# One transformer layer on eight cores: attention in rounds of two tiles around one whole turn, gate values copied out of their bank, gates beside the maxima, a load of its own for gmix

## The chip, the cores and the metric

The kernel runs on the 8 cores of one Trainium2 chip. Each core computes one half (2048 tokens) of one of four sequences and exchanges nothing with the others. The metric is the device time of the slowest core in microseconds. Engines: PE (TensorE, matmuls and transposes), DVE (VectorE), ACT (ScalarE, functions), POOL (GpSimd), SP (issues DMAs). Matmuls write to PSUM, of which a core has eight banks of 128x512 float32.

## The reference, cut to what matters

```python
h = rmsnorm(x, mix_norm_g)                       # x: (4, 4096, 1024)
q, k, v, g_attn, cb, cc, ch, g_conv = split(h @ w_in, 8)   # 512 columns each
# differential attention, 4 heads, two 64-wide score maps each, ALiBi -slope*|t-s|
probs = softmax(s1 + bias) - lam * softmax(s2 + bias)
o_attn = rmsnorm(probs @ v, subln_g) * silu(g_attn)
o_conv = cb * depthwise_conv3(cc * ch) * silu(g_conv)
x = x + concat(o_attn, o_conv) @ w_out
x = x + sigmoid(rmsnorm(x) @ w_ple_gate) * (p @ w_ple_proj)
return rmsnorm(x, final_norm_g)
```

## The kernel before, in words

Each engine works through its own list of instructions in the order in which the program issues them; where an instruction needs another engine, a wait stands in front of it (`need`), and everything behind it on that engine waits too.

*Lead-in (L344 to L500).* 32 tiles of 128 rows of x are loaded by SP into four buffers, squared and summed by ACT, turned into a factor by POOL, scaled by DVE, transposed by PE (L385) and evicted by DVE times `gmix` (L393) into HT. `norm_step(k)` issues the five stages for five successive tiles. A value tile (L447) projects v; `qk_group` (L426) projects k and q, ACT copies them out of the bank, POOL squares them, and `bound` (L413, L416) takes maxima from which the exponents' offset is made (L488 to L500). The constants (gmix, subln, convw, lamv) come by four DMAs of ACT on one semaphore, and the first eviction waits for all of it (`tkc`).

*Attention (L502 to L670, loop at the end).* 16 units (head, 512 queries) are cut into 396 tiles of 128 keys. `emit_S(i)` issues two score matmuls of 64 rows each (L545, L547) into one of two pairs of banks psS, and the exp on ACT (L565); a diagonal tile (group C) first goes through DVE, which adds the bias (L554), then through exp (L560). `emit_PV(i)` multiplies probabilities with values (L584), eight matmuls of 129 columns into three banks psA. At the end of a group DVE takes the sums out (L608, L611), at the end of a unit a chain on POOL (L634 to L656) normalises, and `part2` (L663, L666) transposes the result and multiplies it with the gate.

*Turns.* All other work of PE is cut into turns, each into the one bank psR: 16 gates of the attention (`gate_turn`), 4 groups of a short `halo_turn` and 16 convolution turns (`c_turn`, `h_turn`, `g_turn`, `b_turn`), then for each of 16 row tiles two `y_turn`, a `t_turn`, two `gate_half` and two `pp_half`. A long turn is eight matmuls of 512 columns (`mm8`, L687). In the loop each step issues the scores of tile i, the values of tile i-2, and then up to two turns if a credit, which grows by `pace` with each tile, covers their cost. Part 2 is put at the head of the turns ten tiles after the end of its unit. DVE's later work waits in a background list with due tiles (`later`, `run_bg`); `halo_turn` empties that list first. When the tiles are through, the turns that remain run one after the other over all eight banks (the tail).

The lines of the profile on which the text rests: L447 value tile, L393 eviction of the transposes, L413/L416 maxima, L545/L547 scores, L584 values, L554 diagonal bias, L560/L565 exp, L611/L608 close of a group, L663 part 2, L687 long turns, L702/L704 attention gates, L759/L761 convolution gates.

## Time and profile before

| what | value |
|---|---|
| median of three runs | 989.64 us (988.22 to 990.28) |
| the profiled execution's own time | 989.33 us |
| its span, first to last instruction, slowest core | 988.2 us |
| spans of the eight cores | 984.9 to 988.2 us |
| PE busy | 823.1 us, 83% of the span |
| ACT, DVE, POOL busy | 541.2, 467.4, 263.7 us |
| granted clock of PE, mean | 0.945 of 2.4 GHz |

An engine's busy time is the time in which an instruction of it was under way; the rest is waiting, and a wait is named by the instruction that ended it. The granted clock is the mean over a stretch of two levels, 2.4 GHz (1.00) and 1.2 GHz (0.50).

### The profile page before, as it was taken

The numbers are of one execution on the slowest core, as the hardware profiler recorded it, in microseconds if no ns is written. First come the engines' busy times: TensorE is split into PE (matmuls) and PEld (weight loads), VectorE is DVE, ScalarE is ACT, GpSimd is POOL, SyncE is SP. The second block draws the span as 40 slices with busy tenths as digits, with TensorE's granted clock in tenths as the row PEclk, the third lists the DMA queues.
The fourth block names the chain that finished last, engine by engine and source line by source line (L and its number), as shares of the span: only waits on it lengthen the run. The fifth ranks groups of instructions, "written<-read, shape, count | busy, mean of one in ns | idle before, by whom it ended". The sixth has DMA issues, their size and how long they took to land.

```text
span 988.2 us, 16906 instructions; the slowest of 8 cores (984.9 to 988.2 us)
## 1 busy us (share of the span) xinstructions
PE 823.1 (83%) x6146; PEld 431.3 (44%) x6244; DVE 467.4 (47%) x651; ACT 541.2 (55%) x643; POOL 263.7 (27%) x355
## 2 busy tenths in 40 slices
PE   1798999778758979879999888999797979898594
PEld 0454444334334444434454444554454545454242
DVE  1665544145551764462653533454326263535474
ACT  3243432254444645555565577787777758686132
POOL 2344543413340212030230302041304031212311
PEclk9999999998878989999999999999899989998898
DMA  6673310310020020001070046011100111110131
GB/s 176 177 186 126 110 44 1 52 34 1 1 43 1 2 43 1 1 13 32 1 108 1 1 93 143 1 43 44 44 19 26 43 44 43 44 43 23 43 107 65
DMA packets 13041, 50.00 MB, mean 51 GB/s; under 512 B 1824, under 2 KB 1952, under 8 KB 11680
## 3 DMA queue, kind: packets, MB, share of 16 engines
q1 hardware_dynamic: 9504, 34.61, 10.6%
q0 software_dynamic: 2880, 14.16, 9.3%
q8 instruction: 52, 0.85, 0.3%
q14 instruction: 29, 0.24, 0.1%
q10 hardware_dynamic: 576, 0.14, 0.1%
HBM read 54.67 MB, written 8.39 MB: 64 GB/s over the span
## 4 chain that ended last, share of the span: by engine, by line
PE 68%; DVE 13%; issue 8%; ACT 6%; DMA 2%; POOL 2%; DVEq 0%; ACTq 0%; POOLq 0%
PE psR L687 20%; PE psA L584 17%; PE psS L545 10%; PE psS L426 7%; PE psS L447 4%; DVE ZONE L554 3%; ACT ZONE L565 2%; ACT ZONE L560 2%; DMA MIXC<-lamv 2%; PE psR L426 2%; PE psA L687 2%; DVE ZONE L611 2%; PE psS L687 2%; DVE HT L393 1%; ACT QT L848 1%
## 5 line engine op out<-in xcount | busy, mean ns | idle before, releaser
L565 ACT ACTIVATE ZONE<-psS,bias 128x1024 bf16<-128x1024 f32 (+2 forms) x332 | 337.0, 1070 | 127.1 <-PE psS L547 120.6
L584 PE MATMUL psA<-VA,ZONE 128*128 128x129 bf16 x3034 | 258.6, 228 | 33.4 <-DVE ZONE L611 16.6
L584 PEld LDWEIGHTS psA<-VA,ZONE 128*128 128x128 bf16 x3034 | 181.9, 100 | 130.7 <-issue 126.4
L545 PE MATMUL psS<-QT,KT 64*128 64x512 bf16 (+3 forms) x396 | 152.3, 385 | 27.0 <-ACT ZONE L565 13.5
L687 PE MATMUL psR<-HT,WB 128*128 128x512 bf16 x599 | 152.5, 397 | 17.3 <-DVE KT L761 5.1
L547 PE MATMUL psS<-QT,KT 64*128 64x512 bf16 (+3 forms) x396 | 153.3, 388 | 0.0
L560 ACT ACTIVATE ZONE<-ZONE,negM 128x1024 bf16<-128x1024 f32 x64 | 73.2, 1148 | 72.7 <-DVE ZONE L554 71.9
L687 PEld LDWEIGHTS psR<-HT,WB 128*128 128x128 bf16 x640 | 61.1, 102 | 80.3 <-issue 28.5
L545 PEld LDWEIGHTS psS<-QT,KT 64*128 64x128 bf16 x396 | 36.8, 93 | 121.2 <-issue 104.5
L554 DVE SCALAR_TENSOR_TENSOR ZONE<-T_unit,psS 128x1024 f32<-128x1024 f32 x64 | 75.7, 1215 | 16.8 <-PE psS L547 16.4
L620 POOL TENSOR_TENSOR ZONE<-ZONE 128x1032 f32<-128x1032 f32 x12 | 28.9, 2405 | 122.2 <-DVE ZONE L611 122.2
L850 POOL TENSOR_SCALAR v<-ss 128x1 f32<-128x1 f32 x32 | 7.5, 236 | 198.3 <-ACT QT L848 197.9
L447 PE MATMUL psS<-WB,HT 128*128 128x512 bf16 (+2 forms) x203 | 43.4, 353 | 14.1 <-DVE HT L393 13.8
L634 POOL TENSOR_SCALAR c<-rs,neglam 128x4 f32<-128x4 f32 x16 | 4.3, 268 | 184.7 <-DVE rs L632 184.7
L438 POOL TENSOR_TENSOR MIXC<-KT 128x512 bf16<-128x512 bf16 x32 | 33.7, 1052 | 64.6 <-ACT KT L436 64.5
L436 ACT ACTIVATE KT<-psS 128x512 bf16<-128x512 f32 x25 | 14.9, 597 | 59.0 <-PE psS L426 59.0
L426 PE MATMUL psS<-HT,WB 128*128 128x512 bf16 x192 | 46.7, 379 | 0.4
L611 DVE TENSOR_TENSOR ZONE<-psA,fAB 128x387 f32<-128x387 f32 (+1 forms) x84 | 38.0, 508 | 10.4 <-PE psA L584 10.1
L393 DVE TENSOR_TENSOR HT<-psA,gmix_s 128x1024 bf16<-128x1024 bf16 x32 | 38.9, 1215 | 8.4 <-DMA MIXC<-lamv 8.4
L366 ACT ACTIVATE MIXC<-ZONE 128x1024 bf16<-128x1024 f32 x32 | 33.6, 1050 | 10.7 <-DMA ZONE<-x 10.4
L841 DVE TENSOR_TENSOR WB<-psR,WB 128x512 f32<-128x512 f32 x25 | 17.3, 690 | 46.1 <-PE psR L687 46.1
L687 PE MATMUL psR<-HT,VA 128*128 128x512 bf16 x148 | 35.5, 379 | 2.1 <-DVE VA L871 1.1
(161 smaller groups left out, 1010.5 us busy)
## 6 DMA issues: line engine op xcount, KB each, us to landing
ZONE<-x SPq DMA_DIRECT2D x32, 512.0 KB, 3.6
WB<-x SPq DMA_DIRECT2D x16, 512.0 KB, 4.1
WB<-w_in POOLq DMA_DIRECT2D x7, 1024.0 KB, 10.1
y<-KT SPq DMA_DIRECT2D x11, 512.0 KB, 2.7
y<-VA SPq DMA_DIRECT2D x5, 512.0 KB, 2.6
HT<-w_g POOLq DMA_DIRECT2D x1, 2048.0 KB, 21.2
ZONE<-w_in POOLq DMA_DIRECT2D x1, 1024.0 KB, 11.2
KT<-w_out POOLq DMA_DIRECT2D x4, 256.0 KB, 7.6
```

The source lines that it names most:

```text
L393: ev[k] = DVE.mark(DVE.eng.tensor_tensor(out=HT[:, :, t0_:t0_ + 128], in0=psT[s2].rearrange("p (c t) -> p c t", c=8), in1=gmix[:].unsqueez ...
L426: ins = PE.eng.matmul(b.ap, lhsT=WB[buf][:, c, h * 128:(h + 1) * 128], rhs=HT[:, c, tokc * 512:(tokc + 1) * 512], start=(c == 0), stop=(c ...
L438: sq_tks.setdefault(idx, []).append(POOL.mark(POOL.eng.tensor_tensor(out=SQB[slot + h], in0=dst, in1=dst, op=ALU.mult)))
L447: ins = PE.eng.matmul(b.ap[:, h0 * 128:512], lhsT=HT[:, c, tl * 128:(tl + 1) * 128], rhs=WB[0][:, c, h0 * 128:512], start=(c == 0), stop=( ...
L545: PE.eng.matmul(psS[b][:, s0 * 128:s1 * 128], lhsT=KT[0:64, h, kt * 128:(kt + 1) * 128], rhs=QT[0:64, h, q0 + s0 * 128:q0 + s1 * 128], sta ...
L547: tk_s = PE.mark(PE.eng.matmul(psS[b][:, 512 + s0 * 128:512 + s1 * 128], lhsT=KT[64:128, h, kt * 128:(kt + 1) * 128], rhs=QT[64:128, h, q0 ...
L554: tk_d = DVE.mark(DVE.eng.scalar_tensor_tensor(out=DG[g_].rearrange("p (j q) -> p j q", j=2), in0=T_unit[:, off:off + 512].unsqueeze(1).to ...
L560: tk_E[i] = ACT.mark(ACT.eng.activation(out=ET[e], in_=DG[g_], func=AF.Exp, bias=negM[:, h:h + 1], scale=1.0))
L565: tk_E[i] = ACT.mark(ACT.eng.activation(out=ET[e].rearrange("p (j q) -> p j q", j=2)[:, :, s0 * 128:s1 * 128], in_=psS[b][:].rearrange("p ...
L584: ins = PE.eng.matmul(psA[bk][:, col * 129:col * 129 + 129], lhsT=ET[e][:, j * 512 + s_ * 128:j * 512 + (s_ + 1) * 128], rhs=VA[:, h, kt, ...
L611: tk = DVE.mark(DVE.eng.tensor_tensor(out=dst[:, r0:r0 + n, :], in0=src, in1=fac, op=ALU.mult))
L687: ins = PE.eng.matmul(b.ap, lhsT=lhs(c), rhs=rhs(c), start=(c == 0), stop=(c == 7))
```

## The change

1. *Rounds.* Credit, pace and costs go. A round takes two tiles. If the next turn is long, the round issues both tiles' scores, then the turn, then the values of the two tiles of the round before; if the first of these ends a group, its values stand ahead of the turn. With a short turn, or none, the order is scores, turn, values, scores, values. One turn a round. Due times count rounds, so part 2 comes five rounds after its unit. `halo_turn` no longer empties the background list.
2. *Gates copied out first.* In `gate_turn` and `g_turn` DVE copies the bank to SBUF, which frees the bank; ACT's tanh reads the copy; DVE's product reads tanh and copy, and is issued later (`product`).
3. *Gates beside the maxima.* The four gates of head 0 are issued in the lead-in, over all five banks of its ring, around the last maxima. For this the gates' weights are loaded earlier: from step 20 on, the normalisation and the value tiles advance three tiles in two steps, so that the value weights' buffer comes free sooner.
4. *Loads.* gmix alone comes by ACT with a semaphore of its own; the other constants are issued by SP with `late_consts`. The third x tile is issued only when the value weights have landed.

```diff
-        cslot = Slot(nc, es, "const")
-        for dst, src in [(gmix[:], gmix_d), (subln[:], subln_d), (convw[:], convw_d), (lamv, lam_d)]:
-            tkc = cslot.dma(ACT, dst, src)
+        gslot = Slot(nc, es, "gmix")
+        tk_gmix = gslot.dma(ACT, gmix[:], gmix_d)
...
-            SP.need(xt_free[s])
+            SP.need(xt_free[s], w_ready[0] if k == 2 else None)
...
+        normed = 0
         for s in range(36):
-            if s < 32:
-                norm_step(s)
...
+            for k in range(normed, min(32, s + 1 if s < 20 else s + 1 + (s - 19) // 2)):
+                normed = k + 1
+                norm_step(k)
...
+                v_tile(k % 16, k + 16 if k < 16 else k - 16, ev[k])
+                if k == 31:
+                    w_free[0] = PE.last()
+                    load_w(0, WB_G)
...
+        def gate_turn(ring, h, qc):
+            b = ring.next()
+            tk = mm8(b, w_cols(0, h * 128), ht_cols(qc), w_ready[0], rdy_all)
+            g = n_gate[0] % 2
+            n_gate[0] += 1
+            DVE.need(tk, graw_free[g])
+            b.free = DVE.mark(DVE.eng.tensor_copy(out=GRAW[g], in_=b.ap))
+            ACT.need(b.free, gth_free[0])
+            t_th = ACT.mark(ACT.eng.activation(out=GTH, in_=GRAW[g], func=AF.Tanh, scale=0.5))
+
+            def product():
+                DVE.need(t_th)
+                graw_free[g] = gth_free[0] = T["sga", h, qc] = DVE.mark(DVE.eng.scalar_tensor_tensor(
+                    out=SGA[:, h, qc * 512:(qc + 1) * 512], in0=GTH, scalar=1.0, in1=GRAW[g], op0=ALU.add, op1=ALU.mult))
...
+            return product
+
         rdy_all = ev[31]
+        finish = []
+        for qc in range(4):
+            for f in finish:
+                f()
+            finish = [gate_turn(pring, 0, qc)]
+            if qc < 2:
+                tick()
+            if qc == 1:
+                while deferred:
+                    tick()
...
         def halo_turn(cc):
-            run_bg()
...
-            credit[0] = min(credit[0] + pace(i), 3.0)
-            n = 0
-            while turns and turns[0]["ready"]() and n < 2 and (turns[0]["urgent"] or credit[0] >= turns[0]["cost"] * (0.3 if boundary and n == 0 else 0.8)):
-                pop_turn()
-                n += 1
-            run_bg(i)
+        for p in range(0, NT + 2, 2):
+            slot[0] = p // 2
+            scores = [i for i in (p, p + 1) if i < NT]
+            values = [i for i in (p - 2, p - 1) if i >= 0]
+            turn = turns.popleft() if turns and turns[0]["ready"]() else None
+            if turn and turn["long"]:
+                for i in scores:
+                    emit_S(i)
+                if values and tiles[values[0]]["last"]:
+                    attend(values.pop(0))
+                turn["emit"]()
+                for i in values:
+                    attend(i)
             else:
-                boundary = False
+                for n in range(2):
+                    if scores:
+                        emit_S(scores.pop(0))
+                    if n == 0 and turn:
+                        turn["emit"]()
+                    if values:
+                        attend(values.pop(0))
+            run_bg(slot[0])
```

The order of the instructions at three places. First PE at the start of head 1, with turns of the convolution (L687 before, L495 in the changed kernel; scores L545/L547 and L594/L596, values L584 and L633). Before:

```order
L687 MATMUL psR<-HT,WB 128x512 x8
L545 MATMUL psS<-QT,KT 128x512
L547 MATMUL psS<-QT,KT 128x512
L584 MATMUL psA<-VA,ZONE 128x129 x4
L545 MATMUL psS<-QT,KT 128x512
L547 MATMUL psS<-QT,KT 128x512
L584 MATMUL psA<-VA,ZONE 128x129 x6
L687 MATMUL psR<-HT,WB 128x512 x8
```

Changed, the same place:

```order
L594 MATMUL psS<-QT,KT 128x512
L596 MATMUL psS<-QT,KT 128x512
L594 MATMUL psS<-QT,KT 128x512
L596 MATMUL psS<-QT,KT 128x512
L495 MATMUL psR<-HT,WB 128x512 x8
L633 MATMUL psA<-VA,ZONE 128x129 x14
L594 MATMUL psS<-QT,KT 128x512
L596 MATMUL psS<-QT,KT 128x512
```

The second tile's scores moved ahead of the turn, and the values of two tiles stand together behind it.

Second, PE at the end of the lead-in (L426 and L428 projections, L413 and L415 maxima, L495 `selm` before, gates and then `selm` after). Before:

```order
L426 MATMUL psS<-HT,WB 128x512 x8
L426 MATMUL psS<-HT,ZONE 128x512 x8
L413 MATMUL psA<-MIXC,ones_b 32x512 x8
L495 MATMUL psA<-selm,ones_f 128x4
L545 MATMUL psS<-QT,KT 128x128
```

Changed (the gates are L495 here, `selm` is L542):

```order
L428 MATMUL psS<-HT,WB 128x512 x8
L428 MATMUL psS<-HT,ZONE 128x512 x8
L495 MATMUL psR<-HT,WB 128x512 x8
L495 MATMUL psS<-HT,WB 128x512 x8
L415 MATMUL psA<-MIXC,ones_b 32x512 x8
L495 MATMUL psS<-HT,WB 128x512 x16
L542 MATMUL psA<-selm,ones_f 128x4
L594 MATMUL psS<-QT,KT 128x128
```

Four gates moved in: two ahead of the two last maxima, two between these and the matmul of `selm`.

Third, PE in the second half of the lead-in, where the changed kernel takes two tiles in one step (L385 and L387 transposes, L447 and L449 value tiles). Before:

```order
L385 MATMUL psA<-ident_b,ZONE 128x128 x8
L447 MATMUL psS<-WB,HT 128x512 x8
L426 MATMUL psS<-HT,WB 128x512 x8
L426 MATMUL psS<-HT,ZONE 128x512 x8
L385 MATMUL psA<-ident_b,ZONE 128x128 x8
```

Changed:

```order
L387 MATMUL psA<-ident_b,ZONE 128x128 x8
L449 MATMUL psS<-WB,HT 128x512 x8
L387 MATMUL psA<-ident_b,ZONE 128x128 x8
L449 MATMUL psS<-WB,HT 128x512 x8
L428 MATMUL psS<-HT,WB 128x512 x8
L428 MATMUL psS<-HT,ZONE 128x512 x8
```

A second value tile moved up to directly behind the first, with only the transposes between them.

## Rows read from the trace of the kernel before

**Rows 1.** Busy time by stretch; columns: stretch, length, busy us (x instructions) of each engine, granted clock, DMA.
```profile
190.40:196.60 6.20, 1.24 (x10) 0.74 (x10) 2.00 (x6) 0.60 (x1) 1.76 (x3) 0.82 0.59 89
196.60:907.00 710.40, 614.45 (x4964) 327.24 (x5039) 334.41 (x475) 453.83 (x487) 162.70 (x187) 0.94 0.15 32
...
283.00:303.00 20.00, 8.33 (x62) 5.44 (x62) 5.78 (x12) 4.23 (x5) 8.90 (x9) 0.50 0.14 20
...
484.80:541.00 56.20, 53.93 (x446) 28.46 (x453) 30.07 (x46) 33.55 (x33) 13.52 (x18) 1.00 0.35 48
```

**Rows 2.** Waits of PE in the attention, 196.6 to 907: us in total, times, longest.
```profile
PE psA L584 <- DVE ZONE L611: 16.6, 16, 2.5
PE psS L545 <- ACT ZONE L565: 13.5, 22, 3.3
PE psS L545 <- DVE ZONE L554: 11.5, 10, 3.6
PE psA L584 <- ACT ZONE L560: 11.1, 14, 1.0
PE psR L663 <- POOL ZONE L656: 10.5, 1, 10.5
...
PE psR L663 <- DVE VA L734: 3.8, 1, 3.8
```

**Rows 3.** Timeline of PE at 887: start us, busy us, line, operation, count.
```profile
887.06 0.63 PE L584 MATMUL psA<-VA,ZONE 128*128 128x129 bf16 x8
887.53 1.03 PE L687 MATMUL psR<-KT,SGA 128*128 128x512 bf16 x4
...
889.35 0.39 PE L545 MATMUL psS<-QT,KT 64*128 64x512 bf16 x1
...
889.67 0.63 PE L584 MATMUL psA<-VA,ZONE 128*128 128x129 bf16 x8
890.23 0.39 PE L545 MATMUL psS<-QT,KT 64*128 64x512 bf16 x1
```

**Rows 4.** Timeline of PE at the first two score tiles.
```profile
196.65 0.28 PE L545 MATMUL psS<-QT,KT 64*128 64x128 bf16 x1
...
196.77 0.37 PE L545 MATMUL psS<-QT,KT 64*128 64x256 bf16 x1
```

**Rows 5.** Groups of instructions in the attention: count | busy us, mean ns | idle before, releasers.
```profile
L565 ACT ACTIVATE ZONE<-psS,bias 128x1024 bf16<-128x1024 f32 (+2 forms) x332 | 337.0, 1070 | 127.1 <-PE psS L547 120.6 <-DVE bias L500 6.5
...
L687 PE MATMUL psR<-HT,WB 128*128 128x512 bf16 x599 | 152.5, 397 | 17.3 <-DVE KT L761 5.1 <-DVE SGA L704 4.1 <-DVE VA L734 2.0
...
L761 DVE SCALAR_TENSOR_TENSOR KT<-KT,psR 128x512 f32<-128x512 f32 x16 | 11.0, 686 | 28.0 <-ACT KT L759 28.0
...
L780 DVE SCALAR_TENSOR_TENSOR QT<-VA,convw_s,QT 128x512 f32<-128x512 f32 x16 | 14.3, 896 | 1.8
```

**Rows 6.** DMA issues of the first 3 us: count, KB, us to landing.
```profile
WB<-w_in POOLq DMA_DIRECT2D x1, 1024.0 KB, 18.0
MIXC<-lamv ACTq DMA_DIRECT2D x1, 128.0 KB, 18.9
```

**Rows 7.** DMA issues of the whole run, one line, in the same columns.
```profile
ZONE<-x SPq DMA_DIRECT2D x32, 512.0 KB, 3.6
```

**Rows 8.** Timeline of PE at the first two value tiles.
```profile
22.80 3.57 PE L447 MATMUL psR<-WB,HT 128*128 128x512 bf16 x8 [8.59 <-DVE HT L393]
...
28.45 1.89 PE L447 MATMUL psS<-WB,HT 128*128 128x512 bf16 x8 [1.23 <-DVE HT L393]
```

**Rows 9.** Waits of PE over the whole program, one line.
```profile
PE psS L447 <- DVE HT L393: 13.8, 9, 1.6
```

**Rows 10.** Timeline of PE between the two last maxima.
```profile
193.87 0.40 PE L413 MATMUL psA<-MIXC,ones_b 128*32 128x512 bf16 x4 [0.95 <-DVE mx_all L416]
```

**Rows 11.** Timeline of PE after the attention.
```profile
921.98 1.09 PE L663 MATMUL psS<-ident_f,ZONE 128*128 128x128 f32 x4 [8.16 <-POOL ZONE L656]
...
931.55 1.03 PE L687 MATMUL psR<-KT,SGA 128*128 128x512 bf16 x4
```

More of the change, by code:

```diff
@@ L250, in build_program @@
         ON = zm.take([128, 4, 128], F32)
-        GTH = [zm.take([128, 512], F32) for _ in range(2)]
+        GRAW = [zm.take([128, 512], F32) for _ in range(2)]
+        GTH = zm.take([128, 512], F32)
         UF = Carver(VAF[:, 0:4128], 8256).take([128, 2064], F32)
@@ L674, in emit @@
                 open_part2.clear()
-            turn = dict(cost=4 * MM, emit=emit, ready=lambda: True, urgent=True)
+            turn = dict(long=True, emit=emit, ready=lambda: True)
             open_part2.append(turn)
-            later(10, lambda: turns.appendleft(turn))
-        gth_free = [prologue_done, prologue_done]
-        n_gate = [0]
-        def mm8(b, lhs, rhs, *tks):
-            PE.need(b.free, *tks)
-            for c in range(8):
-                ins = PE.eng.matmul(b.ap, lhsT=lhs(c), rhs=rhs(c), start=(c == 0), stop=(c == 7))
-            return PE.mark(ins)
-        def w_cols(buf, c0):
-            return lambda c: WB[buf][:, c, c0:c0 + 128]
-        def ht_cols(tokc):
-            return lambda c: HT[:, c, tokc * 512:(tokc + 1) * 512]
-        def gate_turn(h, qc):
-            b = ring.next()
-            tk = mm8(b, w_cols(0, h * 128), ht_cols(qc), w_ready[0], rdy_all)
-            g = n_gate[0] % 2
-            n_gate[0] += 1
-            ACT.need(tk, gth_free[g])
-            t_th = ACT.mark(ACT.eng.activation(out=GTH[g], in_=b.ap, func=AF.Tanh, scale=0.5))
-            DVE.need(t_th)
-            b.free = gth_free[g] = T["sga", h, qc] = DVE.mark(DVE.eng.scalar_tensor_tensor(
-                out=SGA[:, h, qc * 512:(qc + 1) * 512], in0=GTH[g], scalar=1.0, in1=b.ap, op0=ALU.add, op1=ALU.mult))
-            if (h, qc) == (NH - 1, 3):
-                w_free[0] = tk
-                later(1, lambda: load_w(0, WB_CONV + 1))
+            later(5, lambda: turns.appendleft(turn))
         conv_buf = [1, 0, 1, 0]
@@ L757, in g_turn, with product @@
             i = conv_i[0] % 2
[L758 to L762 removed]
+            DVE.need(tk, th_free[i], T["h0_done"])
+            b.free = DVE.mark(DVE.eng.tensor_copy(out=TH[i], in_=b.ap))
+            ACT.need(b.free, gth_free[0])
+            t_th = ACT.mark(ACT.eng.activation(out=GTH, in_=TH[i], func=AF.Tanh, scale=0.5))
+            def product():
+                DVE.need(t_th)
+                gth_free[0] = T["sg", cc, tokc] = DVE.mark(DVE.eng.scalar_tensor_tensor(out=TH[i], in0=GTH, scalar=1.0, in1=TH[i],
+                                                                                        op0=ALU.add, op1=ALU.mult))
+            later(0, product)
         def b_turn(cc, tokc):
@@ L931, in build_program @@
             if t >= 0:
-                add_turn(8 * 0.06, lambda t=t: t_turn(t))
+                add_turn(False, lambda t=t: t_turn(t))
                 for half in range(2):
-                    add_turn(8 * MM, lambda t=t, half=half: gate_half(t, half))
-                    add_turn(2 * MM, lambda t=t, half=half: pp_half(t, half))
-        first_cost = sum(t["cost"] for t in list(turns)[:16 + 4 * 17])
-        tile_cost = sum(t["cost"] for t in list(turns)[-7 * 4:])
-        first_end = (unit_end[3, 0] + unit_end[2, 0]) // 2
@@ L940, in build_program @@
-        n_first = 16 + 4 * 17
-        done_turns = [0]
-        credit = [0.0]
-        def pop_turn():
-            t = turns.popleft()
-            t["emit"]()
-            if not t["urgent"]:
-                done_turns[0] += 1
-            credit[0] -= t["cost"]
-        def pace(i):
-            if done_turns[0] < n_first:
-                left = sum(t["cost"] for t in list(turns)[:n_first - done_turns[0]])
-                return left / max(1, first_end - i)
-            return tile_cost / 62.0
```

107 lines of the change are left out of this document (56 added, 51 removed).

## The prediction

> **What bounds the kernel now.** I read the busy time by stretch first, then the waits of PE in the longest stretch, then the timeline of PE where nothing waits. Of the span of 988.2 us the attention takes 710.4, and PE is busy in 614.45 of them [rows 1]: it idles 96.0 us. The granted clock is 0.94 there, so about 12% of the stretch, 85 us, ran at 1.2 GHz and not at 2.4; at most half of that, 42.6 us, is lost. So 710.4 = 571.8 of work at full clock + 42.6 + 96.0. ACT is busy 453.8 of it and DVE 334.4: neither is the bound. In the unit from 484.8 to 541, dense with turns, PE has 53.9 of 56.2 us at clock 1.00 [rows 1]; from 283 to 303 it has 8.3 of 20.0 at 0.50. So PE's work bounds the dense parts, and idle time with the slow clock behind it is the rest.
>
> The idle time by cause [rows 2]: closing a group by DVE (L611) 16.6, the diagonal tiles' bias on DVE (L554) 11.5 and their exp (L560) 11.1, together 39.2; scores that wait for an exp 13.5; and two waits of part 2's transposes, 10.5 and 3.8. The last two stand right behind a halo turn, which flushes the background list and so issues part 2 while its POOL chain has hardly begun. Turns that wait for their one bank cost 17.3 (mostly the turns of L687 on HT and WB) [rows 5]. 11.7 is left in small pieces.
>
> **The rounds.** The trace gives what a switch costs. Values to turn 0.47 (887.06 to 887.53), turn to scores 1.82, scores to values 0.32, values to scores 0.56 [rows 3]. Two tiles and a turn cost 2x0.32 + 0.56 + 0.47 + 1.82 = 3.49 us. In the new order the second scores follow the first. The trace has this once, at 1.2 GHz: 0.12 for 128 columns, which need 0.107 [rows 4]; so the switch is about 0.01, and 512 columns at 2.4 GHz take 0.22. Scores to turn I take as scores to values, 0.32; turn to values has no row: 1.82 less the 0.09 by which values to turn beats values to scores, 1.73 (1.82 if not). Eight more value matmuls of 129 columns add 0.43, so the sixteen take 0.99. The round is 3.27, 0.22 less (0.13 to 0.25).
>
> There are 199 rounds: 121 with a long turn (12 gates, 64 of the convolution, 24 y, 21 gate halves), 15 with part 2, 35 with a short turn, 28 with none. Work: 571.8 - 121x0.22 - four gates that leave (4x1.73) + two y, one gate half and one transpose turn that come in from the tail (5.7) = 544. Idle: part 2's 14.3 goes, because the halo turn no longer flushes. Of the 39.2 I take half away, since in 121 of 199 rounds a turn stands between scores and values and covers the close and the diagonal exp; what is late next there is DVE. The 28 rounds without a turn go at ACT's pace, 2x1.07 [rows 5] against 1.76 on PE: 28x0.38 = 10.6 in place of the 13.5. Bank waits 17.3 and the small pieces 11.7 stay. Sum 59.2 (from 22, if every wait but the last two sums goes, to 82, if only part 2's goes). The clock fell behind idle time, so I scale its 42.6 by 59.2/96: 26.3 (10 to 42.6). Attention 544 + 59.2 + 26.3 = 629.5: 80.9 less (41 to 134).
>
> **Gates copied out.** A gate and a convolution gate were one tanh out of the bank and one product of 686 ns. Now DVE copies the bank, ACT reads the copy and DVE multiplies two SBUF tiles. The copy has the cost of one reading of a bank, 686 ns; the product lies between 686 and 896, the mean of L780, which reads two SBUF tiles [rows 5]; I take 800. 28 of these remain in the attention: 28x0.8 = 22 us more on DVE, beside PE's rounds, where DVE has 376 of 710 us free. It counts as nothing on the path; without that cover it is 22 us. The product is issued behind the round, so a waiting product has the next round's bias on DVE behind it, and ACT's tanh has the next exps behind it; a round of 3.27 leaves ACT 3.27 - 2.14 = 1.1 us for the tanh and its wait.
>
> The Trainium skill, "VectorE: DVE Perf Modes", section on the TRN2 errata, gives reading from SBUF a smaller fixed cost than reading from PSUM, about 65 ns less an instruction. By it the product would be 620 ns and DVE's addition 17 us; the rows above (896 against 686) say the opposite for two SBUF inputs, and the measurement decides.
>
> **The lead-in.** The first value tile waits to 22.80 for the eviction, that for the constants, whose last part lands 18.9 us after its issue at 2.46 [rows 6, 8]. Now gmix has its own slot, and the third x tile is issued behind the value weights. These landed after 18.0 us beside four x tiles; with two tiles fewer (3.6 each alone [rows 7]) I estimate 14 (11 to 18), so the first value tile starts near 15.5. But PE's queue has the transposes of the third tile ahead of the second value tile: load at 15.5, 3.6 to land, then five steps on four engines (square, power, scaling, transposes, with their waits), for which no row stands and I estimate 5: 24.1, against 28.45. So 4 us are won, not 7 (1 to 7).
>
> In the second half the normalisation now runs two tiles in one step four times. Value tile, its cast, the next eviction, value tile is then a chain that no projection covers. The trace shows this chain in the first steps: 1.6 us of waiting each, 13.8 in all [rows 9]. Four times 1.6, less what the old places lost: +5 (0 to 9).
>
> Between the last projection and the first scores lay 6.2 us [rows 1]. Now: two gates (3.45), two bounds, the second behind the reduction of the first (0.95 [rows 10] + 0.4), two gates (3.45), then the rest of the maxima, which waits on DVE for the last gate's copy: from 193.87 [rows 10] to 196.65 [rows 4] it took 2.8. Sum 11.1: +4.9 (2 to 7). The queue position decides here: the matmul of the maxima stands behind the last two gates on PE. Lead-in: -4 + 5 + 4.9 = +6 (-5 to +15).
>
> **The tail.** Before, part 2 starts at 921.98 after 8.16 us of waiting for POOL, and the last four row tiles at 931.55 [rows 11]. That POOL chain stays. One y, one transpose turn with its wait and one gate half no longer stand between them: 9.6 shrinks to 3.7 (part 2, two projections of p, one gate half). -6 (-9 to -3).
>
> **The sum.** 988.2 + 6 - 80.9 - 6 = 907.3 of span. The profiled execution took 989.33, 1.1 beyond its span; the median shown is 989.64. Predicted: 909, with its own range 885 to 935.
>
> **The rivals.** *Waits go almost wholly* (0.13): a turn in each round decouples the engines, as in 484.8 to 541, where 2.3 of 56.2 us are idle. Against it: DVE still has two biases and a close of three instructions in the rounds at each unit's end. Idle 22, clock 10: attention 576, time 855.
>
> *The slow clock settles in rounds without a turn* (0.12). For it: 283 to 303. Against it: from 484.8 to 541 it held 1.00, but that is a dense unit. There PE takes 3.52 a round, not 2.14: 28x1.38 = 39, time 948. The Trainium skill, "TensorE: Matmul & The Clock Gate", section "A second HAM failure mode: psum-queue depth-cycling", names this: matmul groups with small idle gaps between them make the clock oscillate. It speaks against rounds held at ACT's pace; here no stretch without any turn is long enough to show it.
>
> *The rounds don't shed the waits* (0.09), only part 2's, and scores behind scores cost a full switch of 0.1: idle 82, clock 42.6, work +12. Time 960.
>
> *Slower than before: the one bank* (0.06). Each turn's eviction stands in DVE's queue behind the two biases, a close and the convolution's bulk, and the next turn, with sixteen value matmuls behind it on PE, waits for the bank. At 1 us a turn this costs 121 - 17 = 104: time 1013. It decides from about 0.8 us a turn (that eats the 82 us). For it: 17.3 us of such waits already [rows 5]. Against it: a whole round now lies between two turns.
>
> **Chances.** The forecast 0.58; the rivals as given; 0.02 for a time within 2 us of before, which is about what a measurement of this kernel can tell from no change (0.2%). Faster 0.92, same 0.02, slower 0.06. The range goes from the first rival's upper part, 862, to 966, past the second and third.
>
> **What would show it.** Right: idle in the attention near 60 us and no wait of part 2 over 4; long rounds of 3.3 us from scores to scores; first scores near 203; the second value tile near 24. Wrong: waits of the turns on DVE above 40 us, or a granted clock under 0.94 in the attention.

## The result, and the profile after

The changed kernel takes 960.4 us (959.06 to 966.4), the kernel before, beside it, 989.64: a ratio of 0.972 with an interval of 0.967 to 0.977. It is faster, by 2.8% and not by the 8.1% forecast; 960.4 lies in the range on record (862 to 966) and outside the forecast's own (885 to 935). Executions in which the cores of one die ran longer than the others, at a lower clock, are left out of every time and ratio here.

From here on a kernel is read in three stages: lead-in (to the first scores), attention (to the end of the last values), tail. The numbers of stages are medians over the eight cores of the profiled execution. Before: 196.2, 712.9 and 77.8 us; changed: 213.5, 652.5, 88.8. So the attention gained 60.4 (forecast 80.9), the lead-in lost 17.3 (forecast a loss of 6), the tail lost 11.0 (forecast a gain of 6). The profiled core of the changed kernel, by stretch (columns as in [rows 1]: all engines' busy us, granted clock, DMA):

```profile
215.20:869.10 653.90, 584.52 (x5047) 330.74 (x5046) 353.06 (x505) 458.16 (x489) 167.69 (x191) 0.96 0.14 35
869.10:957.90 88.80, 51.83 (x220) 22.74 (x220) 39.14 (x47) 18.07 (x31) 14.17 (x28) 0.80 0.14 54
```

The idle time of PE in the attention is 653.9 - 584.5 = 69.4 us (96.0 in [rows 1]), at a clock of 0.96 and not 0.94; in the tail the clock is 0.80. The 96.0 are too many: core 4, which [rows 1] to [rows 5] show, lacks the records of 75 of 5047 matmuls of the attention (the line of L687 in [rows 5] has 599 of 640), and time without a record counts as idle. By the medians PE idles 91.2 us before and 69.0 in the changed kernel. What PE waited for in the attention, in the columns of [rows 2] (L594 scores, L633 values, L603 diagonal bias, L609 and L614 exp, L660 close of a group, L712 part 2; further down L495 long turns):

```profile
PE psS L594 <- ACT ZONE L614: 21.9, 42, 1.5
PE psS L594 <- DVE ZONE L603: 19.8, 19, 3.6
PE psA L633 <- DVE ZONE L660: 8.9, 8, 2.8
...
PE psA L633 <- ACT ZONE L609: 1.8, 3, 0.9
...
PE psR L712 <- DVE halo_t L750: 0.5, 1, 0.5
```

The groups that answer to the first two of [rows 5]:

```profile
L614 ACT ACTIVATE ZONE<-psS,bias 128x1024 bf16<-128x1024 f32 (+2 forms) x332 | 335.9, 1067 | 84.4 <-PE psS L596 82.6 <-DVE bias L547 1.5
...
L495 PE MATMUL psR<-HT,WB 128*128 128x512 bf16 x608 | 149.7, 391 | 4.8 <-DVE KT L795 1.6 <-DVE ZONE L510 1.6 <-DVE VA L768 0.6
```

Set beside [rows 2] and [rows 5], three things stand out. Part 2 waits 0.5 us at most, where it waited 10.5 and 3.8. The turns wait for their bank 4.8 us in all on L495 with HT and WB, where it was 17.3 (13.1 on core 0, whose records are complete). But scores and values wait for the tiles' exps, biases and closes almost as long as ever: 21.9 + 19.8 + 8.9 + 1.8 = 52.4, before 13.5 + 11.5 + 16.6 + 11.1 = 52.7 (55.3 to the end of the last values, at 910.4 and not 907). Their place moved, from the values to the scores. Of the 21.9 us of waiting for an exp, 10.1 lie in rounds with a gate half, some 0.5 each.

A round in which nothing waits, in the columns of [rows 3]:

```profile
499.83 1.90 PE L495 MATMUL psR<-HT,WB 128*128 128x512 bf16 x8
501.56 1.08 PE L633 MATMUL psA<-VA,ZONE 128*128 128x129 bf16 x16
502.57 0.39 PE L594 MATMUL psS<-QT,KT 64*128 64x512 bf16 x1
...
502.80 0.38 PE L594 MATMUL psS<-QT,KT 64*128 64x512 bf16 x1
...
503.11 1.90 PE L495 MATMUL psR<-HT,WB 128*128 128x512 bf16 x8
```

From turn to turn it takes 3.28 us; the prediction had 3.27 (3.49 before). Where nothing waits, PE's order does what was computed.

The beginning, in the columns of [rows 8]:

```profile
14.85 3.41 PE L449 MATMUL psR<-WB,HT 128*128 128x512 bf16 x8 [0.82 <-DMA WB<-w_in]
23.20 1.01 PE L387 MATMUL psA<-ident_b,ZONE 128*128 128x128 bf16 x8 [4.95 <-DVE HTH L467]
25.01 3.45 PE L449 MATMUL psS<-WB,HT 128*128 128x512 bf16 x8 [0.79 <-DVE HT L395]
```

The first value tile comes 8 us earlier, the second 3.4. The second's eight matmuls take 3.45 us and not 1.89 as before [rows 8]: they run at 1.2 GHz, after PE had stood idle from 18.3 to 23.2.

The tail, one row tile (DVE: L929 output rows, L865 second y out of its bank, L895 transposes out of their bank; PE: L495 gate half):

```profile
905.24 1.28 DVE L929 SCALAR_TENSOR_TENSOR VA<-VA,r,HT 128x1024 f32<-128x1024 f32 x1 [1.85 <-POOL r L876]
906.44 0.68 DVE L865 TENSOR_TENSOR WB<-psA,WB 128x512 f32<-128x512 f32 x1
...
907.04 0.68 DVE L895 COPY VA<-psA 128x1024 bf16<-128x1024 bf16 x1
...
907.86 2.65 PE L495 MATMUL psA<-HT,VA 128*128 128x512 bf16 x8 [3.56 <-DVE VA L895]
```

`out_rows` (L929) had waited 1.85 us for POOL's factor; behind it in DVE's queue stand the two instructions on whose results PE waits, and PE waits 3.56 us.

### The profile page after: what moved, and what is told of

It is laid out like the page before. It is cut to its first block, busy times and chain, and to the rows that moved or that the text cites. A ratio compares the mean times of both kernels' runs of the same rounds, so it can differ in the third digit from the quotient of the medians.

```text
span 957.9 us, 17127 instructions; the slowest of 8 cores (943.2 to 957.9 us)
## 1 busy us (share of the span) xinstructions
PE 809.4 (84%) x6244; PEld 437.9 (46%) x6244; DVE 485.2 (51%) x683; ACT 544.5 (57%) x643; POOL 264.2 (28%) x355
## 4 chain that ended last, share of the span: by engine, by line
PE 66%; DVE 13%; issue 9%; ACT 8%; DMA 2%; POOL 2%; DVEq 0%; ACTq 0%; POOLq 0%; SPq 0%
PE psR L495 22%; PE psA L633 14%; PE psS L594 9%; PE psS L428 7%; ACT ZONE L614 6%; PE psS L449 4%; DVE ZONE L603 3%; DVE ZONE L660 2%; PE psR L428 2%; PE psS L495 2%; DVE HT L395 1%; DMA WB<-w_in 1%; PE psR L449 1%; ACT QT L872 1%; PE psR L912 1%
## 5 line engine op out<-in xcount | busy, mean ns | idle before, releaser
L614 ACT ACTIVATE ZONE<-psS,bias 128x1024 bf16<-128x1024 f32 (+2 forms) x332 | 335.9, 1067 | 84.4 <-PE psS L596 82.6
L633 PE MATMUL psA<-VA,ZONE 128*128 128x129 bf16 x3034 | 228.7, 225 | 14.0 <-DVE ZONE L660 8.9
L633 PEld LDWEIGHTS psA<-VA,ZONE 128*128 128x128 bf16 x3034 | 193.2, 100 | 76.1 <-issue 41.8
L594 PE MATMUL psS<-QT,KT 64*128 64x512 bf16 (+3 forms) x396 | 140.4, 386 | 43.5 <-ACT ZONE L614 21.9
L495 PE MATMUL psR<-HT,WB 128*128 128x512 bf16 x616 | 151.6, 390 | 4.8 <-DVE KT L795 1.6
L596 PE MATMUL psS<-QT,KT 64*128 64x512 bf16 (+3 forms) x396 | 141.8, 389 | 0.0
L609 ACT ACTIVATE ZONE<-ZONE,negM 128x1024 bf16<-128x1024 f32 x64 | 73.2, 1150 | 68.1 <-DVE ZONE L603 64.8
L495 PEld LDWEIGHTS psR<-HT,WB 128*128 128x128 bf16 x616 | 55.4, 99 | 91.7 <-issue 39.4
L603 DVE SCALAR_TENSOR_TENSOR ZONE<-T_unit,psS 128x1024 f32<-128x1024 f32 x64 | 75.4, 1212 | 11.7 <-PE psS L596 10.3
L594 PEld LDWEIGHTS psS<-QT,KT 64*128 64x128 bf16 x396 | 31.6, 94 | 90.4 <-issue 67.8
L669 POOL TENSOR_TENSOR ZONE<-ZONE 128x1032 f32<-128x1032 f32 x12 | 31.3, 2607 | 118.7 <-DVE ZONE L660 118.7
L449 PE MATMUL psS<-WB,HT 128*128 128x512 bf16 (+2 forms) x200 | 47.0, 382 | 18.3 <-DVE HT L395 18.3
L495 PE MATMUL psR<-HT,VA 128*128 128x512 bf16 x184 | 47.5, 405 | 4.5 <-DVE VA L895 4.5
L428 PE MATMUL psS<-HT,WB 128*128 128x512 bf16 x208 | 50.5, 387 | 0.0
L683 POOL TENSOR_SCALAR c<-rs,neglam 128x4 f32<-128x4 f32 x16 | 7.8, 486 | 154.5 <-DVE rs L681 150.7
L660 DVE TENSOR_TENSOR ZONE<-psA,fAB 128x387 f32<-128x387 f32 (+1 forms) x84 | 38.0, 506 | 11.9 <-PE psA L633 11.6
L395 DVE TENSOR_TENSOR HT<-psA,gmix_s 128x1024 bf16<-128x1024 bf16 x32 | 38.8, 1213 | 0.0
L454 DVE CAST VA<-psS 128x512 bf16<-128x512 f32 (+2 forms) x25 | 15.7, 628 | 41.8 <-PE psS L449 41.8
## 6 DMA issues: line engine op xcount, KB each, us to landing
HT<-w_g POOLq DMA_DIRECT2D x1, 2048.0 KB, 21.4
ZONE<-w_in POOLq DMA_DIRECT2D x1, 1024.0 KB, 11.5
```

The costliest lines, as they stand in the source:

```text
L395: ev[k] = DVE.mark(DVE.eng.tensor_tensor(out=HT[:, :, t0_:t0_ + 128], in0=psT[s2].rearrange("p (c t) -> p c t", c=8), in1=gmix[:].unsqueez ...
L428: ins = PE.eng.matmul(b.ap, lhsT=WB[buf][:, c, h * 128:(h + 1) * 128], rhs=HT[:, c, tokc * 512:(tokc + 1) * 512], start=(c == 0), stop=(c ...
L449: ins = PE.eng.matmul(b.ap[:, h0 * 128:512], lhsT=HT[:, c, tl * 128:(tl + 1) * 128], rhs=WB[0][:, c, h0 * 128:512], start=(c == 0), stop=( ...
L495: ins = PE.eng.matmul(b.ap, lhsT=lhs(c), rhs=rhs(c), start=(c == 0), stop=(c == 7))
L594: PE.eng.matmul(psS[b][:, s0 * 128:s1 * 128], lhsT=KT[0:64, h, kt * 128:(kt + 1) * 128], rhs=QT[0:64, h, q0 + s0 * 128:q0 + s1 * 128], sta ...
L596: tk_s = PE.mark(PE.eng.matmul(psS[b][:, 512 + s0 * 128:512 + s1 * 128], lhsT=KT[64:128, h, kt * 128:(kt + 1) * 128], rhs=QT[64:128, h, q0 ...
```

## The experiments

Each kernel ran four to six times beside the kernel before; the time is the median, the stages are read as above.

| kernel | us | ratio to before, 95% | first scores | attention | tail |
|---|---|---|---|---|---|
| before | 989.6 to 990.8 | 1 | 196.2 | 712.9 | 77.8 |
| changed | 960.4 | 0.972, 0.967 to 0.977 | 213.5 | 652.5 | 88.8 |
| e1 due times | 941.9 | 0.953, 0.951 to 0.955 | 211.1 | 647.5 | 71.7 |
| e2 pace | 950.0 | 0.960, 0.959 to 0.962 | 204.8 | 652.0 | 89.3 |
| e3 third tile | 958.2 | 0.968, 0.966 to 0.970 | 210.6 | 652.8 | 88.9 |
| e4 gates | 954.5 | 0.964, 0.963 to 0.966 | 206.8 | 653.7 | 88.9 |
| c1 four edits | 929.4 | 0.938, 0.937 to 0.939 | 199.1 | 653.7 | 71.8 |
| e6 c1, no copies | 960.5 | 0.969, 0.968 to 0.971 | 199.0 | 683.6 | 72.2 |
| e8 c1, interleaved | 925.9 | 0.934, 0.933 to 0.936 | 198.4 | 652.5 | 70.6 |
| e5 before, halo | 970.8 | 0.980, 0.978 to 0.981 | 196.0 | 693.1 | 77.4 |
| e9 e5 and copies | 985.5 | 0.995, 0.994 to 0.997 | 196.0 | 708.8 | 78.1 |
| c2 c1, constants | 926.9 | 0.936, 0.935 to 0.937 | 195.5 | 654.5 | 72.9 |
| c3 c2, turn first | 929.8 | 0.939, 0.938 to 0.941 | 195.8 | 660.7 | 70.1 |
| c4 c2, hybrid | 930.0 | 0.938, 0.937 to 0.940 | 195.7 | 657.6 | 70.2 |
| d1 c2, no bias | 885.5 | 0.894, 0.893 to 0.896 | 195.1 | 614.0 | 73.2 |

How far two executions differ by themselves can be read from e1, whose lead-in and attention hold the same instructions as those of the changed kernel: its first scores come at 211.1 and not 213.5, its attention takes 647.5 and not 652.5. Differences of that size between two rows are no effect that is shown.

**The lead-in and the tail: e1 to e4, c1, c2.** e1 gives the tail its old due times (the number of turns after which a piece of DVE's later work is issued), and changes nothing else:

```diff
-                later(1, lambda: x1n(t))
+                later(3 if in_tail else 1, lambda: x1n(t))
...
-                later(1, lambda: out_rows(t))
+                later(3 if in_tail else 1, lambda: out_rows(t))
```

(and 1 for 0 for both norms, so four due times in all).

> The changed kernel with the old due times (1 and 3 turns) for the norms, the scaled rows and the output rows in the tail only; in the rounds they stay at 0 and 1. Theory: the shorter due times put the output rows, which wait for the sum of squares, ahead of the next evictions in VectorE's queue, and that is all of the tail's loss: the tail (end of the values to the end) falls from 88.8 us to near 78 as before or, with the one transpose, two y and one gate half that it has less, to 72; the gate halves' waits for the copy at L895 fall from 3.6-3.9 us to near 1.1; time 944 to 951. Rival: the tail is longer because of the slow clock that it inherits from the part 2 chain (10.7 us of waiting): then it stays within 3 us, time 957 to 961.

The theory holds, at its lower end: the tail falls to 71.7, which is 6.1 below before. The time, 941.9, is even below the 944 forecast, but that is the spread of lead-in and attention. The longest waits of PE in the tail, in e1 and then in the changed kernel:

```profile
PE psS L712 <- POOL ZONE L705: 10.7, 1, 10.7
PE psA L495 <- DVE VA L897: 3.5, 3, 1.3
```

```profile
PE psA L495 <- DVE VA L895: 10.7, 3, 3.6
PE psS L712 <- POOL ZONE L705: 10.7, 1, 10.7
```

The POOL chain of the last part 2 costs 10.7 us in both, so the rival is out: with that wait unchanged, the loss is gone. e2, e3 and e4 each take one edit of the lead-in back:

```diff
-            for k in range(normed, min(32, s + 1 if s < 20 else s + 1 + (s - 19) // 2)):
+            for k in range(normed, min(32, s + 1)):
...
-            SP.need(xt_free[s], w_ready[0] if k == 2 else None)
+            SP.need(xt_free[s])
...
-        for h in range(1, NH):
+        for h in range(NH):
```

> The changed kernel with one tile of normalisation per step to the end, as before; all else as changed. Theory: the four doubled steps cost 9.8 us of the lead-in (four waits of about 2 us and two falls of the clock): first scores from 215.2 to about 206, time about 951. The prediction's price for them was 5: first scores 210, time 955. Rival: the chain of square, power, scaling, transposes and eviction is late in single steps too, so the waits spread over the steps: first scores within 2 us of 215, time 958 to 962; or the gates' weights, now asked for five steps later, arrive late and the gates beside the maxima wait: first scores over 215, and the wait stands at the first gate.

The first scores come 8.7 us earlier than in the changed kernel, 6.3 earlier than in e1: the theory, and more than the prediction's 5.

> The changed kernel without the wait of the third x tile for the value weights; gmix keeps its own slot, the other constants stay late. Theory: that wait leaves TensorE idle from 18.3 to 23.2 us and its clock falls twice before 45 us; without it the weights land later (18 us after issue and not some 12), the first value tile comes at 19 to 21 and not 14.8, but the third tile's rows are there, the second value tile comes by 24 and the clock stays up: by the first key projection 3 to 6 us are won, time 954 to 957. Rival: the transfers only share the same bandwidth, what the tiles win the weights lose: first scores within 1.5 us of 215, time 959 to 962.

Neither is shown. The first scores come 2.9 us earlier than in the changed kernel but 0.5 earlier than in e1, and the interval of the ratio overlaps that of the changed kernel. The first value tile came at 16.7, not at 19 to 21.

> The changed kernel with all 16 gates in the rounds, none beside the maxima. Lead-in: from the last projection to the first scores 6.4 us as before and not 12.1, first scores near 209.5. Theory (the move gives as much as it takes): four rounds of the 28 without a turn become long, from 2.66 to about 3.5 us each, +3.4, and the turns behind them come four rounds later, one or two of them in the tail, +2: time 959 to 961, no difference. Rival: rounds without a turn fall less and the clock of the stretch 253 to 294 stays up, so the gates cost nothing there: time 953 to 956.

The time is the rival's. From the end of the last projection to the first scores PE takes 6.4 us, as before, where it took 12.0 with the gates there: 5.6 less, on every core. The attention is 1.2 longer, less than the spread, so what the four gates cost in the rounds of head 0 is not resolved.

> The changed kernel with the four edits together: old due times in the tail, one tile of normalisation per step, no wait of the third x tile, all 16 gates in the rounds. Theory: the four losses lie in different places and add up: from 960.4, tail -17.1, first scores -8.7 (pace), -2.9 (third tile) and -6.7 (gates), attention +1.2: 926. Rival: the pace and the third tile both repair the same falls of the clock before 45 us and the pace gives 2 to 3 us less with the gates gone from the end of the lead-in: 930 to 935.

It takes 929.4, just short of the rival's 930. The first scores come at 199.1; the steps added up make 195.2 counted from the changed kernel and 200.0 counted from e1, so whether pace and third tile overlap stays open. Something in the lead-in was still late, since before they came at 196.2. DVE and then PE of c1, where PE waits longest:

```profile
33.40 0.22 DVE L325 TENSOR_TENSOR MIXC<-MIXC 128x64 f32<-128x64 f32 x1 [4.38 <-DMA MIXC<-lamv]
...
34.95 1.22 DVE L395 TENSOR_TENSOR HT<-psA,gmix_s 128x1024 bf16<-128x1024 bf16 x1
```

```profile
36.31 3.57 PE L449 MATMUL psS<-WB,HT 128*128 128x512 bf16 x8 [7.64 <-DVE HT L395]
```

The lambda product (L325), which waits for constants that land at 33, stands ahead of the fourth eviction (L395) in DVE's queue. c2 issues these operations four steps later:

```diff
             if s == 2:
                 late_consts()
+            if s == 6:
+                late_ops()
```

> The kernel with the four edits, and the operations on the late constants (lambda products, bias tables) issued at step 6 and not at step 2, their loads at step 2 as before. Theory: VectorE's queue stood from 28.4 to 32.5 us at the lambda product, which waits for constants that land at 33, ahead of the fourth eviction; TensorE waits 7.3 us there and its clock falls. Without it first scores come at 190 to 193 in place of 199, time 920 to 923. Rival: the fourth tile's rows are late as well (x tiles beside the key weights land after 9 to 12 us), so the wait only gets a new name: first scores 196 to 199, time 926 to 929.

```profile
29.57 1.89 PE L452 MATMUL psS<-WB,HT 128*128 128x512 bf16 x8 [1.63 <-DVE HT L398]
```

That wait is 1.63 and the fourth value tile comes at 29.57, not at 36.31. Of these 6.7 us, 3.6 arrive at the first scores, and about 2.5 us in the time: the mechanism is the theory's, the gain the rival's. Why not more arrives stays open.

**The attention: e5, e6, e8, e9.** e5 is before with a halo turn that flushes only the convolution's pending steps:

```diff
         def halo_turn(cc):
-            run_bg()
+            for e in [e for e in bg if e[1].__name__ in ("conv_a", "conv_b")]:
+                bg.remove(e)
+                e[1]()
```

> The kernel before, with one edit: the halo turn flushes only the convolution's two pending steps and no longer the whole list, so part 2 of a unit is no longer issued beside it while its GpSimd chain runs. Theory: the waits of 10.5 and 3.8 us at part 2's transposes go, and with them the fall of the clock behind them: attention 713 to between 693 and 699, time 970 to 976. Rival: the turn that stood behind the wait only meets the close of the next unit or its bank instead: 984 to 988; the gain of the rounds is then the rounds' alone.

The theory holds: the attention falls from 712.9 to 693.1, a third of what the change gains there. PE's idle time falls from 91.2 to 79.2 us, the clock rises from 0.941 to 0.959. e6 is c1 without the copies:

```diff
-            DVE.need(tk, th_free[i], T["h0_done"])
-            b.free = DVE.mark(DVE.eng.tensor_copy(out=TH[i], in_=b.ap))
-            ACT.need(b.free, gth_free[0])
-            t_th = ACT.mark(ACT.eng.activation(out=GTH, in_=TH[i], func=AF.Tanh, scale=0.5))
+            ACT.need(tk, th_free[i], T["h0_done"])
+            t_th = ACT.mark(ACT.eng.activation(out=TH[i], in_=b.ap, func=AF.Tanh, scale=0.5))
```

(the same in the attention's gates; the product then reads tanh and bank).

> The kernel with the four edits, and the gates of attention and convolution again as before: tanh out of the bank, product of tanh and bank, no copy; order and due times of the rounds stay. Theory A: the copy is what took the turns' waits for their one bank from 17.3 us to about 4 in the attention; without it the bank is held through tanh and product, the waits of the turns return by 8 to 13 us: 934 to 939. Theory B (the prediction's: the bank waits stay what they are, the copy only adds VectorE work): a whole round lies between two turns, the bank is free in any case, and VectorE is relieved of 28 copies of some 0.7 us, so the scores that wait for the bias of the diagonal tiles (19.8 us) wait 3 to 6 us less: 920 to 923. Within 2 us of the kernel with the four edits neither holds.

Theory A holds, three times as large as put: 30 us of attention. The turns wait for the products (L514, L769) behind which the bank comes free:

```profile
PE psR L495 <- DVE SGA L514: 17.8, 13, 2.2
PE psR L495 <- DVE KT L769: 17.3, 16, 4.9
PE psS L582 <- DVE ZONE L591: 10.5, 10, 3.2
...
PE psR L700 <- DVE SGA L514: 3.9, 2, 2.1
```

One such wait (L597 exps of two diagonal tiles, L648 close, L510 tanh, L514 product, L591 bias of the diagonal tiles):

```profile
213.12 2.28 ACT L597 ACTIVATE ZONE<-ZONE,negM 128x1024 bf16<-128x1024 f32 x2 [2.07 <-DVE ZONE L591]
...
214.92 1.36 DVE L648 TENSOR_TENSOR ZONE<-psA,fAB 128x387 f32<-128x387 f32 x3 [0.81 <-PE psA L621]
215.31 0.58 ACT L510 ACTIVATE ZONE<-psR 128x512 f32<-128x512 f32 x1
216.20 0.67 DVE L514 SCALAR_TENSOR_TENSOR SGA<-ZONE,psR 128x512 bf16<-128x512 f32 x1
...
217.01 1.89 PE L495 MATMUL psR<-HT,WB 128*128 128x512 bf16 x8 [1.81 <-DVE SGA L514]
```

The tanh stands behind the two exps in ACT's queue and starts at 215.31; the product stands behind the close in DVE's and ends at 216.87; only then can the next turn begin. In a round in which nothing waits the next turn needs the bank 1.55 us after the last has ended (3.28 - 1.73). The scores' waits for the bias fall too, from 20 to 10.5 us, as theory B said, but that is the smaller part. e8 is c1 with another order of the rounds:

```diff
-            if turn and turn["long"]:
+            if False:
```

> The kernel with the four edits, and in rounds with a long turn the order scores, turn, values, scores, values in place of scores, scores, turn, values, values; turns per round and due times stay. Theory: a round of two tiles and a turn costs 3.50 us in place of 3.28 where nothing waits; 121 rounds by 0.22 make +26.6, less what the waits of scores and values hide of it: 945 to 953. Rival: rounds that wait absorb it (idle time falls from 69 us by half), +10 or less: 926 to 936.

The rival holds, and more: there is no loss at all. PE's idle time in the attention falls from 66.6 to 49.1 us, and some 5 us come back through the clock (0.962 to 0.970 of 653 us). The attention less idle time and slow clock, PE's work, grows by some 22 us, where 26.6 were put. Loss and gain cancel. The waits, which answer to 22.6, 20.3, 6.8 and 1.1 us in c1:

```profile
PE psS L584 <- ACT ZONE L604: 12.6, 17, 1.5
PE psS L584 <- DVE ZONE L593: 11.3, 8, 3.9
...
PE psA L623 <- DVE ZONE L650: 8.0, 9, 2.8
PE psA L623 <- ACT ZONE L599: 5.8, 9, 0.9
```

e9 puts the copies into e5:

> The kernel before with the halo turn that no longer flushes the list (970.75 on its own), and the gates copied out of their bank first; credits, order and due times stay as before. Theory A (the copies pay only together with the rounds, where two exps stand ahead of the tanh in ScalarE's queue and the next turn comes 1.5 us behind the last): in the credit order the turns wait only some 9 us for gates' products (rows SGA 4.1, KT 4.6), so copies give 2 to 9 us: 962 to 969. Theory B (the copies are worth their 30 us in any order): attention from 693 to near 663, time 940 to 946; then the rounds themselves are worth only some 10 us.

Neither holds: in the credit order the copies cost 15.7 us of attention. The turns' waits for the products mostly go, but the scores wait longer, 19.1 and 16.7 us where e5 has 13.6 and 11.4:

```profile
PE psS L546 <- ACT ZONE L566: 19.1, 24, 3.3
PE psS L546 <- DVE ZONE L555: 16.7, 13, 3.6
```

The idle time is 82.2, not 79.2; the granted clock 0.934 and not 0.959. Some 10 of the 15.7 us are lost in the first 33 tiles, in head 0 (the stretch in e9, then in e5; columns: length, busy us of PE, clock, DMA):

```profile
195.00:305.00 110.00, 85.11 (x532) 0.77 0.11 20
```

```profile
195.00:305.00 110.00, 90.20 (x608) 0.85 0.11 20
```

Why the clock falls more often there when the gates are copied stays open.

**What holds the rounds: c3, c4, d1.** c3, in rounds with a long turn:

```diff
+                diag = [i for i in (p - 2, p - 1) if 0 <= i < NT and tiles[i]["g"] == "C"]
+                if diag:
+                    turn["emit"]()
                 for i in scores:
```

> The same as the kernel with the operations at step 6, and in rounds behind a round with diagonal score tiles the long turn is issued ahead of the two score tiles. Theory: 20 us of the attention are scores that wait for VectorE's bias on the two diagonal tiles of the round before; a turn of 1.73 us ahead of them covers most: these waits fall to 5 to 9 us, attention from 653.7 to 638 to 645, time 9 to 15 below the kernel with the operations at step 6. Rival: VectorE is late in any case (two biases of 1.21 us and a close in one round), the wait moves to the values or to the turn's bank: within 3 us of that kernel.

```profile
PE psS L589 <- ACT ZONE L609: 31.1, 56, 1.5
...
PE psS L589 <- DVE ZONE L598: 8.4, 6, 3.8
...
PE psA L628 <- ACT ZONE L604: 6.3, 16, 0.9
PE psR L500 <- DVE ZONE L515: 6.2, 6, 1.7
```

The wait it aimed at falls as expected, 20.2 to 8.4; waits for an exp rise from 21.4 to 31.1 and 1.6 to 6.3, those of turns for a copy from 1.6 to 6.2. The attention gets longer by 6, the time by 3: the rival, though the wait moved to the exps and not where the rival put it.

> The kernel with the four edits and the constants' operations at step 6; in rounds that hold a diagonal score tile or follow one (29 of the 121 long ones) the order is scores, turn, values, scores, values, in the others scores, scores, turn, values, values. Theory: the waits that the interleaved order sheds (66.6 to 49.1 us of idle time) are those at the diagonal tiles, and the 0.22 us per round that it costs are lost everywhere; in 29 rounds it costs 6 us and sheds 10 to 17, so the time falls by 5 to 11, to 917 to 923. Rival: the attention's length is set by what ScalarE and VectorE need round by round, any order of TensorE gives the same 651 to 655 us: 925 to 929.

The rival, a little worse than it put it: the attention takes 657.6, the time is 930.0. d1 leaves the distance term of the diagonal tiles out of the computation:

> The kernel with the four edits and the constants' operations at step 6, with the distance term of the 64 diagonal score tiles left out of the computation: their exp reads the bank, as that of all other tiles, and VectorE's 64 biases of 1.21 us go. Theory: the diagonal bias is what is late in the rounds at a unit's end; the waits of scores for it (20.2 us), of values for its exp (1.6) and part of the waits for a close (7.2) go, and with them some of the slow clock: attention from 654.5 to 620 to 632, time 895 to 905. Rival: ScalarE is as late as VectorE there (two exps of 1.07 in a round of 2.0 us of matmuls), the waits turn up as waits for an exp: less than 10 us, 918 to 926.

```profile
PE psS L589 <- ACT ZONE L599: 22.3, 42, 1.5
```

The theory holds and is exceeded: the attention takes 614.0, 40.5 us less; idle 43.0 and not 68.0, clock 0.987 and not 0.962. The waits for an exp did not grow (22.3, in c2 21.4). So at a unit's end it is VectorE with its bias that is late, and not ScalarE.

Late by what? d1 takes away both the 1.21 us of each bias and its place in DVE's queue, and does not tell the two apart. The trace of the changed kernel says more: before each of the 19 biases on which scores waited, DVE had worked without a pause. Eleven stood right behind the bias of the other diagonal tile (6.9 us of waiting), eight right behind other work: convolution, products of gates, rows of the output (13.0 of the 19.8 us). The longest (L669 close of a unit on POOL, L812 convolution, L783 product of a gate):

```profile
352.42 2.74 POOL L669 TENSOR_TENSOR ZONE<-ZONE 128x1032 f32<-128x1032 f32 x1 [16.32 <-DVE ZONE L660]
...
353.04 2.67 DVE L812 TENSOR_TENSOR MIXC<-QT,KT 128x512 bf16<-128x512 f32 x1
355.63 0.68 DVE L783 SCALAR_TENSOR_TENSOR KT<-ZONE,KT 128x512 f32<-128x512 f32 x1
356.23 2.34 DVE L603 SCALAR_TENSOR_TENSOR ZONE<-T_unit,psS 128x1024 f32<-128x1024 f32 x2
357.58 0.37 PE L594 MATMUL psS<-QT,KT 64*128 64x512 bf16 x1 [3.63 <-DVE ZONE L603]
```

A kernel that issues the bias ahead of that work was not run. The best kernels with the whole computation are e8 and c2, 0.934 and 0.936 of before.

## Why the prediction was wrong

Of the 51 us missed, some 20 are the attention's, 17 the tail's and 11 the lead-in's; the rest is that the cores lie further apart in the changed kernel, and the slowest counts. In each stage one step failed.

*The attention (80.9 forecast, 60.4).* By the medians the gain has three parts: PE's work fell by some 26 us (27.8 forecast), what the slow clock costs by some 14 (16.3 forecast), idle time by 22 (36.8 forecast). So the idle time failed, and in it the step "of the 39.2 I take half away, since ... a turn stands between scores and values and covers the close and the diagonal exp", together with the 10.6 put for the exps. By these two the tiles' waits should have fallen from 52.7 to 30.2; they are 52.4. A turn covers what the values wait for; but the new order puts both scores first, and these wait for a bank that bias or exp still holds. "Bank waits 17.3 ... stay" failed the other way: 4.8 are left, and without that the sum would be further off.

With the step fails the way the sum was made: 121 x 0.22 was taken off the work while the waits were reduced independently. e8 against c1 shows that the two hang together: an order that spares PE some 22 us of work gives no time while other engines are late, because the work comes back as waits. c3 and c4 moved waits and gained nothing; d1 names VectorE as the engine that is late at the diagonal tiles.

One reading was off from the start: the 96.0 us of idle time hold 6 us of matmuls without a record (on core 0, with all of them, 90.0 are idle in the same stretch), and the 571.8 of work are too low by as much.

*Copies "beside PE's rounds ... as nothing on the path".* This failed in both directions: in the rounds the copies are worth 30 us (e6), in the order of the kernel before they cost 15.7 (e9). The price of the product was nearly right: 800 ns was taken, it is 751 on the mean,

```profile
L783 DVE SCALAR_TENSOR_TENSOR KT<-ZONE,KT 128x512 f32<-128x512 f32 x16 | 12.0, 751 | 4.2 <-ACT ZONE L779 4.2
```

against 686 for the product that read the bank [rows 5]. A few long records lift these means: the median of L783 is 684, that of the product before 689. The 896 of L780, from which the prediction read that two SBUF inputs cost more, is such a mean too; twelve of its sixteen take 750 to 752 ns and four some 1330. The Trainium skill, "VectorE: DVE Perf Modes", section on the TRN2 errata, would have a product from SBUF 65 ns faster than one from PSUM; with medians of 684 against 689 it is not.

What was missed is what a copy does: it takes the bank out of the chain through ScalarE and VectorE. The rival of the one bank had the right mechanism, but for a kernel without copies: there the turns wait 39 us (17.8 + 17.3 + 3.9 of part 2), with copies 4.8. "A whole round now lies between two turns" was false: 1.55 us do.

*Part 2's stall* was right: 14.3 of idle time and a share of the clock were forecast, e5 gives 19.8 us.

*The clock* was right in size: 26.3 us lost were forecast, 0.043 of 652.5, 28, is the most that went. The rival that it settles in rounds without a turn holds in two of three places (8, 11 and 7 such rounds, among few others; columns as in [rows 1]):

```profile
262.27:288.21 25.94, 19.59 (x151) 11.03 (x150) 17.84 (x29) 15.44 (x17) 14.24 (x15) 0.74 0.22 42
545.21:570.75 25.54, 21.42 (x222) 12.60 (x221) 12.11 (x20) 22.12 (x22) 8.04 (x10) 1.00 0.68 144
654.48:676.36 21.88, 17.37 (x143) 9.75 (x142) 10.90 (x17) 17.28 (x18) 9.99 (x11) 0.77 0.14 49
```

All 28 take 74.5 us, 2.66 each; the forecast had 2.14, the rival 3.52. The clock fell at 270.6, after waits of PE of 1.0, 0.3 and 1.1 us, and at 659.7, after one of 2.8 us; in the middle stretch waits of 1.2 and 0.9 us went by at 1.00. So the rule that gaps between groups make the clock oscillate (the Trainium skill, "TensorE: Matmul & The Clock Gate", "A second HAM failure mode: psum-queue depth-cycling") does not alone decide it here.

*The lead-in (6 lost forecast, 17.3).* Doubled steps were put at 5 and cost 6.3 to 8.7 (e2); gates beside the maxima were put at 4.9 and cost 5.6 (e4). What failed is "So 4 us are won": the start lost about 3 (17.3 less the two others; in c1, without them, the first scores come 2.9 us later than before). It did gain 3.7 us at the second value tile (27.6 to 23.9) but nothing is left at the fourth (35.9 in both): the late constants' operations stand in DVE's queue ahead of the fourth eviction, 1.5 us of work and on five of eight cores a wait for their data, and this queue was not followed. Nor does a gain at the start arrive at its end: in c2 the fourth tile comes 5.5 us earlier than before, the first scores 0.7.

*The tail (a gain of 6 forecast, a loss of 11).* The shorter due times in `y_turn` and `pp_half` were in the diff and were put at nothing, without a reason; they cost 17.1 us (e1). With the old ones the term comes out as computed: 71.7, 6.1 below before.

*The rival that had the time.* "Only part 2's" waits go, 960, came out to the microsecond by luck. One of its two reasons held (the tiles' waits stayed), the other not (scores behind scores cost no switch), and the bank waits fell against it. Its attention was 680.6 us, 28 too long, and its lead-in and tail were the forecast's, 28 too short.

The signs of being wrong did not come either: the turns' waits stayed far below 40 us and the clock above 0.94. Both looked at the attention alone, and at the turns and the clock there; none looked at the scores' waits, the lead-in or the tail.

## What to carry to other kernels

Saved work of the busiest engine counts only where that engine does not wait: sum waits and work together, and ask which engine sets the round. A due time or a late constant is an edit to a queue: list what stands behind the waiting instruction on its engine, and what stands ahead of the one that others wait for. A copy that frees a single bank is worth the chain that it takes the bank out of, not the copy's duration, and in an order in which that chain is not late it can cost time.

## What the runs showed that was not expected

The second y, the transposes, the scaled rows and the output rows share DVE's queue so closely that four due times are worth 17.1 us (e1), more than any one edit of the lead-in.

The same tail has two lengths. In the profiled execution of c1 it takes 70.4 to 70.6 us at a granted clock of 0.90 on four cores and 72.9 or 73.0 at 0.85 on the other four, with the same instructions. What decides between the two stays open.

Some of VectorE's instructions that read two SBUF tiles take longer beside POOL. L812 in the lines above takes 2.67 us while POOL's L669 runs; its median is 0.69. On the profiled core of the changed kernel nine such long records (of the convolution's L804 and L812 and the products L783 and L516) end 0.55 us behind the end of an instruction of POOL that ran beside them. So part of what is late on VectorE at a unit's end may be POOL's doing; no run here moves POOL's work to show how much.
